# Row norms by token tile and half row, inside the stage that makes the rows

**Trace summary.** The page is one execution under the profiler, slowest core; times in us unless marked ns, Lnnn a source line. Parts: engine busy times, 40 slices in busy tenths (PEclk is TensorE's granted clock), DMA queues, the critical chain, the costliest instruction groups (busy, mean ns, idle before and its releaser), DMA issues. The chain is left out here.

```text
span 1502.7 us, 18758 instructions
## 1 busy us (share of the span) xinstructions
PE 1413.5 (94%) x6860; PEld 745.0 (50%) x6860; DVE 528.1 (35%) x1227; ACT 277.2 (18%) x539; POOL 32.7 (2%) x41
## 2 busy tenths in 40 slices
PE   5997879999999999999969998899999999999996
PEld 1435346544445454545449853644545454545453
DVE  1366424232323232222335962522323222222223
ACT  1025311111111111111112341211111111111111
POOL 3011000000000000000000000000000000000000
PEclk8999989999999999999989999899999999999998
DMA  9966764899999999999780475669999999999990
GB/s 350 355 238 213 311 241 194 336 405 419 418 408 415 409 418 413 410 420 409 325 320 29 155 263 220 266 271 400 416 420 396 422 417 401 422 418 413 409 404 30
DMA packets 88159, 510.93 MB, mean 340 GB/s; under 512 B 23736, under 2 KB 25831, under 8 KB 29359
## 3 DMA queue, kind: packets, MB, share of 16 engines
q1 hardware_dynamic: 84191, 507.81, 84.0%
q10 hardware_dynamic: 3552, 2.24, 0.5%
q0 software_dynamic: 368, 0.25, 0.1%
HBM read 507.20 MB, written 3.06 MB: 340 GB/s over the span
## 5 line engine op out<-in xcount | busy, mean ns | idle before, releaser
L1567 PE MATMUL bank<-ring,W 128*64 128x512 f32 x1056 | 241.1, 598 | 0.0
L1529 PE MATMUL bank<-ring,W 128*64 128x512 f32 x1088 | 239.3, 592 | 0.9 <-DVE W L1316 0.9
L1529 PE MATMUL bank<-ring,hT 128*64 128x512 f32 x1024 | 225.2, 592 | 0.0
L1409 PE MATMUL bank<-pick,split 128*128 128x256 f32 x1120 | 166.7, 292 | 0.0
L1374 DVE SCALAR_TENSOR_TENSOR split<-bank,W,split 128x512 fp32r<-128x512 f32 x132 | 99.1, 751 | 190.1 <-ACT split L1207 185.5
L1348 DVE TENSOR_TENSOR W<-W,bank 128x256 f32<-128x256 f32 x66 | 41.0, 621 | 353.8 <-ACT W L1197 353.8
L1529 PEld LDWEIGHTS bank<-ring,W 128*64 128x64 f32 x1088 | 78.9, 137 | 154.6 <-issue 154.6
L1529 PEld LDWEIGHTS bank<-ring,hT 128*64 128x64 f32 x1024 | 73.6, 137 | 146.2 <-issue 146.2
L1508 PE MATMUL bank<-split,pickT 128*128 128x512 f32 x528 | 140.7, 408 | 3.3 <-DVE split L1374 3.3
L1409 PEld LDWEIGHTS bank<-pick,split 128*128 128x128 f32 x1120 | 142.3, 190 | 1.0 <-issue 1.0
L1207 ACT ACTIVATE split<-bank,W 128x512 fp32r<-128x512 f32 x132 | 90.7, 687 | 244.3 <-PE bank L1567 244.3
(11 more groups left out here) (246 smaller groups left out, 1040.4 us busy)
## 6 DMA issues: line engine op xcount, KB each, us to landing
ring<-in_exp_w_gate SPq DMA_DIRECT2D x132, 1024.0 KB, 9.0
ring<-in_exp_w_up SPq DMA_DIRECT2D x132, 1024.0 KB, 11.4
ring<-in_exp_w_down SPq DMA_DIRECT2D x132, 1024.0 KB, 10.1
ring<-in_ada_w SPq DMA_DIRECT2D x48, 1024.0 KB, 6.8
ring<-in_pw_w SPq DMA_DIRECT2D x4, 2048.0 KB, 10.1
ring<-in_w_in SPq DMA_DIRECT2D x4, 1952.0 KB, 11.9
ring<-in_w_out SPq DMA_DIRECT2D x1, 4096.0 KB, 14.8
ring<-in_pw_w SPq DMA_DIRECT2D x1, 4096.0 KB, 16.5
```

Of the source, the lines that this page charges most:

```text
L1409: last = pe.matmul(bank[:, k * QS:(k + 1) * QS], h[:, t, kk * P:(kk + 1) * P], pick[:, v, t, :], start=(t == 0 and h is H_hi), stop=(t == ...
L1529: last = pe.matmul(banks[4][64 * b:64 * b + 64, :], xgT[v][:, k, c0:c0 + 64], gu(slot(2 * u + b), k), start=(k == 0), stop=(k == KC - 1))
L1567: last = pe.matmul(banks[6 + h][64 * b:64 * b + 64, :], UT[:, j, 64 * b:64 * b + 64], down(slot(2 * u + b), j, h), start=(j == 0), stop=(j ...
```

**Old kernel.**

- median of 3 runs: 1505.33 us (1502.72 to 1506.05)
- the profiled execution, device time: 1504.68 us
- its span in the trace: 1502.7 us
- TensorE busy: 1413.5 us (94%)
- VectorE busy: 528.1 us (35%)
- ScalarE busy: 277.2 us (18%)
- GpSimd busy: 32.7 us (2%)
- moved by DMA: 510.93 MB, 340 GB/s over the span
- TensorE busy, 212 to 222 us (norm after attention): 3.68 us
- TensorE busy, 937 to 947 us (norm after the convolution): 4.12 us
- granted TensorE clock in these two stretches: 0.66, 0.66 of full speed

**Task.**

```python
def rms_norm(x, w):
    xf = x.astype(jnp.float32)
    y = xf * lax.rsqrt(jnp.mean(xf * xf, axis=-1, keepdims=True) + EPS)
    return (y * w.astype(jnp.float32)).astype(x.dtype)

for l in range(DEPTH):
    mod = (c_act @ ada_w[l] + ada_b[l])[:, None, :]
    sh1, sc1, g1, sh2, sc2, g2 = jnp.split(mod, 6, axis=-1)
    h = rms_norm(x, norm1_w[l]) * (1 + sc1) + sh1
    mix = attention_mixer(h, ...) if l % 2 == 0 else conformer_conv(h, ...)
    x = x + g1 * mix
    h = rms_norm(x, norm2_w[l]) * (1 + sc2) + sh2
    x = x + g2 * moe_ffn(h, ...)
```

**Modification.** The norm's semaphores are made once for the whole program and counted on from norm to norm, so that a norm can begin in the stage before. The square of a tile is taken in two halves of 512 columns, each as soon as its half of the rows is added; mean, power, scaling and transposes go tile by tile. The transposes and the modulation of the next stage's norm are the last work of the stage that makes the rows (attention, first expert stage, convolution). In the expert stage both means are made before both scalings. Router and shared weights of an expert stage are requested at the end of the attention (after half of the attention's value products) and of the convolution (after the last rows are added) instead of at the start of the expert stage. In the attention two scratch places and the computation of the modulation vectors (`affine`) move. The work computed is the same.

```diff
+        def square_half(act, s, t, h):
+            cols = slice(512 * h, 512 * h + 512)
+            act.activation(XN[:, t, cols], X[:, t, cols], ACT.Square, scale=D ** -0.5,
+                           accum_out=half_ss[h][:, t:t + 1]).then_inc(s["squared"][0], 1)
+
+        def row_mean(dve, s, t):
+            wait_norm(dve, s, "squared", 2 * t + 2)
+            dve.scalar_tensor_tensor(ms[:, t:t + 1], half_ss[0][:, t:t + 1], EPS, half_ss[1][:, t:t + 1],
+                                     ALU.add, ALU.add).then_inc(s["mean"][0], 1)
+
+        def row_rstd(pool, s):
+            for t in range(TT):
+                wait_norm(pool, s, "mean", t + 1)
+                pool.tensor_tensor(rstd[:, t:t + 1], ms[:, t:t + 1], eps_half[:, t:t + 1], ALU.pow
+                                   ).then_inc(s["rstd"][0], 1)
+
+        def scale_row(dve, s, t):
+            wait_norm(dve, s, "rstd", t + 1)
+            dve.tensor_scalar(XN[:, t, :], X[:, t, :], rstd[:, t:t + 1], None, ALU.mult).then_inc(s["xn"][0], 1)
+
+        def turn_rows(pe, s, first_bank):
+            for t in range(TT):
+                wait_norm(pe, s, "xn", t + 1)
+                for k in range(KC):
+                    last = pe.transpose(banks[first_bank + k // 2][:, (k % 2) * T + t * P:(k % 2) * T + (t + 1) * P],
+                                        XN[:, t, k::KC], ident)
+                    if t == 1 and k % 2:
+                        last.then_inc(s["turned"][0], 1)
...
+        def load_router(sp, l):
+            sp.dma_start(RW, router_w[l].rearrange("(p k) e -> p k e", k=KC)).then_inc(router_in[l], 16)
+            with nc.allow_non_contiguous_dma("rows for every partition"):
+                sp.dma_start(RB, router_b[l].partition_broadcast(P)).then_inc(router_in[l], 16)
+            g3 = shared[:, 0:2 * KC * FF].rearrange("p (m k f) -> p m k f", m=2, k=KC)
+            sp.dma_start(g3[:, 0], sh_w_gate[l].rearrange("(p k) f -> p k f", k=KC)).then_inc(sh_in[l], 16)
+            sp.dma_start(g3[:, 1], sh_w_up[l].rearrange("(p k) f -> p k f", k=KC)).then_inc(sh_in[l], 16)
+            sp.dma_start(shared[:, 2 * KC * FF:].rearrange("p (j n) -> p j n", j=2),
+                         sh_w_down[l].rearrange("(f j) n -> f j n", j=2)).then_inc(sh_in[l], 16)
...
 attention, SyncE:
                     load_first_pair(sp, 0, 1)
+
+                    sp.wait_ge(pv_done, 8)
+                    load_router(sp, 0)
...
 attention, ScalarE (the convolution's has the same four lines, with 12, (1, 1) and bank 0):
+                    for t in range(TT):
+                        for h in range(2):
+                            act.wait_ge(x_added, 2 * t + h + 1)
+                            square_half(act, nx, t, h)
+                    act.wait_ge(ab_step, 6)
+                    modulate_act(act, nx, 0, 1, first_bank=4)
...
 attention, VectorE:
-                    dve.wait_ge(mod_in, 32)
-                    affine(dve, mod_chain[0], 0, 1)
-                    affine(dve, mod_chain[0], 1, 0)
...
-                            dve.tensor_tensor(X[:, t, cols], X[:, t, cols], tmp, ALU.add)
+                            dve.tensor_tensor(X[:, t, cols], X[:, t, cols], tmp, ALU.add).then_inc(x_added, 1)
+                        if t == 0:
+                            dve.wait_ge(mod_in, 32)
+                            affine(dve, mod_chain[0], 0, 1)
+                            affine(dve, mod_chain[0], 1, 0)
+                        row_mean(dve, nx, t)
+                        scale_row(dve, nx, t)
+                    modulate_dve(dve, nx, 0, 1, first_bank=4)
...
 expert stage:
-                    sp.dma_start(RW, router_w[l].rearrange("(p k) e -> p k e", k=KC)).then_inc(router_in, 16)
...
-                    norm_pool(pool, ns)
                     clear_last_phase(pool)
...
-                    norm_act(act, ns, l, 1)
...
+                    if nx:
+                        for t in range(TT):
+                            for h in range(2):
+                                act.wait_ge(x_done[t], h + 1)
+                                square_half(act, nx, t, h)
+                        modulate_act(act, nx, 1, 0)
...
-                    norm_dve(dve, ns, l, 1)
...
+                    if nx:
+                        for t in range(TT):
+                            row_mean(dve, nx, t)
+                        for t in range(TT):
+                            scale_row(dve, nx, t)
+                        modulate_dve(dve, nx, 1, 0)
...
-                    norm_pe(pe, ns)
                     wait_h(pe, ns)
...
+                    if nx:
+                        pe.wait_ge(gated, 4)
+                        turn_rows(pe, nx, 0)
...
 convolution:
                     load_first_pair(sp, 1, 1)
+                    sp.wait_ge(x_added, 2 * TT)
+                    load_router(sp, 1)
...
-                            dve.tensor_tensor(X[:, t, cols], X[:, t, cols], tmp, ALU.add)
+                            dve.tensor_tensor(X[:, t, cols], X[:, t, cols], tmp, ALU.add).then_inc(x_added, 1)
+                        row_mean(dve, nx, t)
+                        scale_row(dve, nx, t)
+                    modulate_dve(dve, nx, 1, 1)
...
-                    norm_pe(pe, ns)
                     wait_h(pe, ns)
...
+                    turn_rows(pe, nx, 0)
```

More of the change, by code:

```diff
@@ L151, in pk, with norm, wait_norm @@
             return row.rearrange("(p k) -> p k", k=KC)
-        def norm_sems(tag):
-            return {k: sem(f"{tag}_{k}") for k in
-                    ("squared", "mean", "rstd", "xn", "turned", "h_dve", "h_act")}
+        norm_sem = {k: sem(f"norm_{k}") for k in ("squared", "mean", "rstd", "xn", "turned", "h_dve", "h_act")}
+        def norm(i):
+            later = max(i - 1, 0)
+            before = {"squared": TT * (i > 0) + 2 * TT * later, "mean": (i > 0) + TT * later,
+                      "rstd": (i > 0) + TT * later, "xn": TT * i, "turned": 4 * i, "h_dve": 4 * i, "h_act": 4 * i}
+            return {k: (norm_sem[k], before[k]) for k in norm_sem}
+        def wait_norm(eng, s, key, v):
+            eng.wait_ge(s[key][0], s[key][1] + v)
         XN = W[:, 0:TT * D].rearrange("p (t d) -> p t d", t=TT)
@@ L167, in square_rows, with modulate_act @@
                 act.activation(XN[:, t, :], X[:, t, :], ACT.Square,
-                               accum_out=ss[:, t:t + 1]).then_inc(s["squared"], 1)
-        def modulate_act(act, s, l, which):
+                               accum_out=ss[:, t:t + 1]).then_inc(s["squared"][0], 1)
+        def modulate_act(act, s, l, which, first_bank=0):
             for j in (1, 3):
-                act.wait_ge(s["turned"], j + 1)
+                wait_norm(act, s, "turned", j + 1)
                 for k in (2 * j, 2 * j + 1):
-                    act.activation(hT[:, k, :], banks[j][:, (k % 2) * T:(k % 2 + 1) * T], ACT.Identity,
+                    act.activation(hT[:, k, :], banks[first_bank + j][:, (k % 2) * T:(k % 2 + 1) * T], ACT.Identity,
@@ L175, in modulate_act @@
                                    bias=AB[:, l, which, 1, k:k + 1],
[L176 to L180, removed]
+                                   scale=AB[:, l, which, 0, k:k + 1]).then_inc(s["h_act"][0], 1)
         def norm_pool(pool, s):
-            pool.wait_ge(s["mean"], 1)
-            pool.tensor_tensor(rstd, ms, eps_half[:, 0:2], ALU.pow).then_inc(s["rstd"], 1)
+            wait_norm(pool, s, "mean", 1)
@@ L186, in scale_rows @@
+            pool.tensor_tensor(rstd, ms, eps_half[:, 0:2], ALU.pow).then_inc(s["rstd"][0], 1)
         def scale_rows(dve, s):
-            dve.wait_ge(s["squared"], 2)
-            dve.tensor_scalar(ms, ss, 1.0 / D, EPS, ALU.mult, ALU.add).then_inc(s["mean"], 1)
-            dve.wait_ge(s["rstd"], 1)
+            wait_norm(dve, s, "squared", 2)
+            dve.tensor_scalar(ms, ss, 1.0 / D, EPS, ALU.mult, ALU.add).then_inc(s["mean"][0], 1)
+            wait_norm(dve, s, "rstd", 1)
             for t in range(TT):
@@ L191, in scale_rows, with modulate_dve @@
                 dve.tensor_scalar(XN[:, t, :], X[:, t, :], rstd[:, t:t + 1], None,
-                                  ALU.mult).then_inc(s["xn"], 1)
-        def modulate_dve(dve, s, l, which):
+                                  ALU.mult).then_inc(s["xn"][0], 1)
+        def modulate_dve(dve, s, l, which, first_bank=0):
             for j in (0, 2):
-                dve.wait_ge(s["turned"], j + 1)
+                wait_norm(dve, s, "turned", j + 1)
                 for k in (2 * j, 2 * j + 1):
-                    dve.tensor_scalar(hT[:, k, :], banks[j][:, (k % 2) * T:(k % 2 + 1) * T],
+                    dve.tensor_scalar(hT[:, k, :], banks[first_bank + j][:, (k % 2) * T:(k % 2 + 1) * T],
@@ L199, in modulate_dve @@
                                       AB[:, l, which, 0, k:k + 1], AB[:, l, which, 1, k:k + 1],
[L200 to L204, removed]
+                                      ALU.mult, ALU.add).then_inc(s["h_dve"][0], 1)
         def norm_pe(pe, s):
```

(71 more changed lines are left out.)

3 lines of the change are left out of this document (1 added, 2 removed).

**Effect.** Change in run time: -0.56%.

| | before | changed |
|---|---|---|
| median of 9 runs | 1507.8 us (1502.72 to 1513.52) | 1499.07 us (1494.39 to 1502.28) |
| the profiled execution, device time | 1504.68 us | 1494.39 us |
| its span in the trace | 1502.7 us | 1492.6 us |

The ratio is 0.9944, with a 95% interval of 0.9925 to 0.9963: the changed kernel is 5.6 to 11.3 us faster by that interval. The median of before is 1507.8 us here, as six runs were added to the three of the first table.

The account below looks back on a forecast made before the run. TensorE was taken to bound the two expert loops, with the change acting on the three stage boundaries. Terms 3.8 + 3.8 + 2.7 + 1 = 11.3 us; predicted 1494.5 us, range 1491 to 1499.5.

Parts of the forecast that it names:

- TensorE bounds the expert loops, so what comes ahead shifts their end one for one: Both expert loops: TensorE busy 511.23 of 513 us from 975 to 1488 us, so earlier starts move loop ends equally.
- 3.8 + 3.8 + 2.7 us at the three boundaries: Last addition to next stage's first product: 3.8 us less at the last and attention boundaries, 2.7 us less before the convolution.
- The earlier weights are not waited for; issuing them early mainly makes room for the first pair of experts: Expert stages' router and shared weights: not waited for in either trace; early issue mainly makes room, no us counted.
- About 1 us comes back from the clock, as the gaps are shorter: Router products after attention, 7.06 against 4.72 us: shorter TensorE idling may return part of 2.3 us, counted as 1 us.
- The way to the slower side, weights that land late: Convolution's vectors about 7 us later, last stage's first pair 4 us later: could hold stages, about 1509 us; slower 0.02.

**Why the prediction was right, and where a step failed.**

The measured gain is 8.7 us between the medians (1507.8 to 1499.07 us), the forecast was 10.8 us (1505.33 to 1494.5 us, range to 1499.5 us). Its terms add up to 11.3 us, which would have been 1494.0 us; the other 0.5 us was left off without a reason. Direction and bulk were right. The measured median lies only 0.4 us inside the upper end of the range, so that it stayed inside is in part luck: runs of the changed kernel spread over 8 us (1494.39 to 1502.28 us), and the median of before rose by 2.5 us when six runs were added. In the first pair of traces the three boundaries gave 10.67 us, where 10.3 us were forecast, and the clock took 1.95 us, where it was to give 1 us.

**The main cause of the outcome** is the shorter chain between a stage's last addition to the rows and the next stage's first product. It fell from 9.78 us (attention to experts), 9.81 us (experts to convolution) and 9.78 us (convolution to experts) to 5.62, 7.06 and 6.02 us, by 10.67 us in all, and to 5.62, 7.06 and 5.62 us in a second trace. Three kernels that each leave something out show which parts it takes. With the norm in its new place and the weights early, but the norm not split, the three stretches took 29.84 us together (29.37 us before) and the kernel 1508.45 us. With the split norm in its new place, but router and shared weights requested at the stage's start, they took 29.33 us and the kernel 1508.05 us. With the weights early and the norm left as it was, 31.80 us and 1509.1 us. The kernel before took 1506.26 us beside them. So the two boundaries ahead of an expert stage need place, split and early weights; the one ahead of the convolution keeps its 7.06 us without the early weights.

**"TensorE bounds the expert loops, so what comes ahead shifts their end one for one": right.** From the first expert product of the first expert stage to its last addition it took 521.25 us before and 521.18 us after, though it began 4 us earlier. In a second trace of the changed kernel it was 523.70 us; its loop proper was no longer, the 2.5 us came in the last steps behind it.

**"3.8 + 3.8 + 2.7 us at the three boundaries": right within 0.4 us each.** Measured were 4.16 us (attention), 3.76 us (last) and 2.75 us (convolution). For the expert boundaries the sum had been made piece by piece, of what remains behind the last addition, at durations read or estimated from the trace before; for the convolution 7.1 us had been estimated as a whole. The 0.4 us that the attention boundary gave beyond the forecast come with the clock: the last eight transposes, forecast at 1.84 us, took 1.34 us there, as the clock fell only during them, and 1.97 us at the last boundary. In the second trace they took 1.16 us at the last boundary, and the chain there was 5.62 us too. The boundary ahead of the convolution gains least because there all 16 transposes stay behind the last addition, as forecast.

**"The earlier weights are not waited for; issuing them early mainly makes room for the first pair of experts": the step that was wrongly read.** They were not waited for in the kernel before because its norm took 9.8 us and hid their landing. With the norm cut and the weights requested at the stage's start, TensorE's idle time of 7.17 us ended with the router bias, and the router products started 11.24 us after the last addition instead of 5.62 us. Without the early issue the two expert boundaries would have given nothing. In the forecast this made no difference to the sum, because the change has both parts.

**"About 1 us comes back from the clock, as the gaps are shorter": failed, the term was mis-sized and had the wrong sign.** The term came from the router products, which took 7.06 us after attention and 4.72 us at the last boundary in the kernel before. But TensorE's idle time ahead of the norm's transposes was the same at both, 6.40 and 6.41 us, so the length of the gap was not what set them apart. At the last boundary the clock had come back to 1.00 at about 945.7 us and fell again at about 949.1 us, under the router products. Windows of the kernel before; the third figure from the right is the granted clock:

```profile
943.00:945.00 2.00, 2.00 (x12) 2.00 (x10) 1.29 (x3) 1.02 (x2) 0.00 (x0) 0.50 1.00 420
...
946.50:948.00 1.50, 1.45 (x13) 1.48 (x14) 0.00 (x0) 1.26 (x1) 0.00 (x0) 1.00 1.03 437
948.00:950.00 2.00, 2.00 (x16) 2.00 (x16) 0.00 (x0) 0.00 (x0) 0.00 (x0) 0.78 0.98 414
950.00:952.00 2.00, 2.00 (x11) 2.00 (x12) 0.27 (x1) 0.28 (x1) 0.00 (x0) 0.50 1.04 438
```

In the changed kernel the clock fell to 0.50, 1.2 GHz, at both expert boundaries all the same, with a gap of 3.0 us in TensorE's work, and the 32 router products took 7.06 us at each. From them to the first expert product 30.5 and 29.8 us passed, and in a second trace 30.5 and 30.75 us, against 30.0 and 28.4 us before. So 1 us too much was counted, and in the pair of first traces 1.95 us was lost. Part of that may be the chance of one trace: among the kernels whose gaps were left open the 28.4 us stand alone. The last stage took 30.3 us with the norm unsplit in its new place, 30.2 us with the weights alone early, and 30.8 us with them late. With TensorE's gaps filled with transposes whose results are not used, the clock stayed at 1.00 at the attention boundary, and the same stretch took 25.1 us. The gap had brought the low clock there, and the change had not made it short enough. The Trainium skill's page "TensorE: Matmul & The Clock Gate" (section "What's actually happening") says that the gate follows how busy the engine has been recently. By that rule the attention boundary agrees: the clock was 1.00 in every window from 212.5 us on with the gaps filled, and 0.50 from about 215 us with them open. At the last boundary it once fell with the gaps filled and TensorE busy with router products; what brought that fall is open.

**The way to the slower side, weights that land late, was not seen.** The convolution's vectors were issued 6.9 us behind the last addition instead of 0.3 us. ScalarE, which waits for them, began 10.0 us behind the convolution's first product instead of 6.3 us, but TensorE was busy without a break over the convolution's first 60 us, and from its first product to its last addition it took 153.52 us, as before (153.60 us). The second trace of the changed kernel had 156.18 us there, with TensorE as busy over those 60 us and the clock at 0.86 in the first 10 us, so this was not a wait for the vectors. In the last stage TensorE waited for none of the first pair's weights.

**What to carry to other kernels.**

Where a barrier stands between two stages, list what remains behind the last piece of data, piece by piece at traced durations: this gave the two expert boundaries within 0.4 us. A load that nobody waits for is hidden by the work beside it; when that work is cut, the load has to move too, so judge it against the new time and not the old trace. A part of a change may show nothing: with the split, the early loads or the norm's new place and split left out, the kernel took 1508.45, 1508.05 and 1509.1 us against 1506.26 us before, no gain in any of them, and with all together it was 0.56% faster.

**What the runs showed of the hardware.**

- SyncE's issues count toward a block's end. Five transfers issued behind the last addition took it from 937.28 to 939.50 us and held the next stage's squares by 2.4 us.
- The bias load of only 32 KB took 5.36 us from issue to its use where it went out second, behind the 256 KB router weights and ahead of 3 MB of shared weights, and it landed 4.6 us after issue in the changed kernel, at the last boundary. The router weights landed 2.5 us after issue there. For a single transfer issued from GpSimd the Trainium skill's page "DMA: Bandwidth & Descriptors" (section "Anatomy of one DMA — SWDGE (gpsimd) path") gives a fixed part of about 2.0 us plus the bytes at 436 GB/s, an estimate of 2.6 us for 256 KB. The transfers here were issued by SyncE through a hardware queue; the router weights' 2.5 us are close to that estimate all the same. For the bias it would be 2.1 us, and the measured 4.6 us decides.
- A kernel's spread from run to run goes along with the granted clock. The kernel before, for one, took 1510.55 us at a mean clock of 0.965 and 1499.54 us at 0.973. Two traces can differ by several microseconds in stretches that a change did not touch: in two traces of the changed kernel, 7.5 us apart, the three hand-offs repeated within 0.4 us, and the convolution between them took 153.52 and 156.18 us.
